# A decoder trunk in two streams: weight tiles shared in one stage of the first half instead of three

### What does this kernel compute?

```python
def swiglu(x, w_in, w_out):
    g, u = jnp.split(x @ w_in, 2, axis=-1)
    return (jax.nn.silu(g) * u) @ w_out

def trunk(x, ...):
    for layer in range(DEPTH):
        x = layer_norm(ALPHA * x + 0.5 * swiglu(x, ffn1...), ...)
        if layer % 2 == 0:
            m, s = retention_mixer(x, pos, ret_states[j], ...)
        else:
            m, cb, h = rglru_mixer(x, conv_states[j], lru_states[j], ...)
        x = layer_norm(ALPHA * x + m, ...)
        x = layer_norm(ALPHA * x + 0.5 * swiglu(x, ffn2...), ...)
```

### What was edited?

One constant. It is read by `shared`, by `tile_of` through it, and by the planner, which sets the lead from it.

```diff
-SHARED = 3
+SHARED = 1
```

### What does the profiler show before the change?

The page is one execution under the profiler, slowest core; times in us unless marked ns, Lnnn a source line. Parts: engine busy times, 40 slices in busy tenths (PEclk is TensorE's granted clock), DMA queues, the critical chain, the costliest instruction groups (busy, mean ns, idle before and its releaser), DMA issues.

```text
span 3027.7 us, 47249 instructions; the slowest of 8 cores (2985.1 to 3027.7 us)
## 1 busy us (share of the span) xinstructions
PE 2888.7 (95%) x16105; PEld 1371.8 (45%) x16416; DVE 1422.2 (47%) x2378; ACT 1114.4 (37%) x1645; POOL 397.9 (13%) x521
## 2 busy tenths in 40 slices
PE   6999899979999999989999999999999999999997
PEld 3444444434444444434444444444444444444453
DVE  1224565762352267554424434564442244775733
ACT  1213444442232164643323332443233135446522
POOL 2001222100001033330000010100000001414300
PEclk9999999989999999988899999999999999999998
DMA  9865367748899999998867833334434434433541
GB/s 200 202 163 130 97 174 189 192 121 213 211 222 223 251 254 200 221 234 218 250 211 215 257 126 125 126 119 150 140 129 144 145 136 134 145 111 123 172 161 60
DMA packets 169974, 521.61 MB, mean 172 GB/s; under 512 B 18576, under 2 KB 21520, under 8 KB 169488
## 3 DMA queue, kind: packets, MB, share of 16 engines
q1 hardware_dynamic: 106112, 353.80, 34.7%
q0 software_dynamic: 28816, 97.66, 21.0%
q10 hardware_dynamic: 34816, 67.12, 6.8%
HBM read 475.96 MB, written 140.20 MB: 204 GB/s over the span
## 4 chain that ended last, share of the span: by engine, by line
PE 85%; DMA 4%; DVE 4%; issue 3%; ACT 2%; POOL 0%; DVEq 0%; SPq 0%; ACTq 0%; POOLq 0%
PE ps L1173 84%; DVE s_xa L1829 1%; DMA s_wb<-wts 1%; DMA s_regC<-sret 1%; DVE s_xa L1833 1%; DMA s_xa<-xT 1%; PE ps L1177 1%; DMA wbf<-s_wb 1%; ACT s_regC L1581 1%; DVE s_reg L1833 1%; DVE s_reg L1829 1%; DMA ret_s<-s_regC 1%; ACT L1581 1%; ACT s_reg L1581 0%; DVE s_reg L1843 0%
## 5 line engine op out<-in xcount | busy, mean ns | idle before, releaser
L1173 PE MATMUL ps<-s_xb,s_wb 128*128 128x512 bf16 x7125 | 1640.6, 385 | 68.6 <-ACT s_xb L1581 32.1
L1173 PEld LDWEIGHTS ps<-s_xb,s_wb 128*128 128x128 bf16 x7296 | 713.2, 99 | 928.6 <-issue 155.5
L1173 PE MATMUL ps<-s_reg,s_wb 128*128 128x512 bf16 x3760 | 863.1, 383 | 29.4 <-DVE s_reg L1829 10.8
L1829 DVE TENSOR_TENSOR s_reg<-ps,s_reg 128x512 bf16<-128x512 f32 (+2 forms) x382 | 258.2, 681 | 926.2 <-PE ps L1173 813.0
L1581 ACT ACTIVATE s_reg<-ps 128x512 bf16<-128x512 f32 (+2 forms) x550 | 320.8, 592 | 925.6 <-PE ps L1173 919.3
L1173 PEld LDWEIGHTS ps<-s_reg,s_wb 128*128 128x128 bf16 x3856 | 375.1, 99 | 473.5 <-issue 63.3
L1833 DVE SCALAR_TENSOR_TENSOR s_xa<-s_xa,s_pder,ps 128x512 f32<-128x512 f32 x320 | 226.2, 743 | 201.0 <-PE ps L1173 159.7
L1581 ACT ACTIVATE s_xb<-s_xa,s_pder 128x512 bf16<-128x512 f32 x160 | 114.4, 720 | 365.8 <-DVE s_xa L1833 340.2
L2197 POOL DMA_DIRECT2D s_wb<-wts x185 | 99.6, 540 | 1053.8 <-PE ps L1173 828.1
L1581 ACT ACT_TABLE_LOAD x134 | 171.9, 1283 | 169.9 <-PE ps L1173 87.6
L1833 DVE SCALAR_TENSOR_TENSOR s_reg<-ps,s_ptab,s_reg 128x512 bf16<-128x512 bf16 (+3 forms) x184 | 126.7, 741 | 32.8 <-PE ps L1177 17.8
(11 more groups left out here) (107 smaller groups left out, 1531.5 us busy)
## 6 DMA issues: line engine op xcount, KB each, us to landing
s_wb<-wbf SPq DMA_DIRECT2D x433, 512.0 KB, 4.0
s_wb<-wts POOLq DMA_DIRECT2D x177, 512.0 KB, 9.2
wbf<-s_wb SPq DMA_DIRECT2D x177, 512.0 KB, 8.8
s_regC<-sret ACTq DMA_DIRECT2D x64, 512.0 KB, 7.0
ret_s<-s_regC ACTq DMA_DIRECT2D x64, 512.0 KB, 7.2
s_xa<-xT SPq DMA_DIRECT2D x16, 512.0 KB, 10.4
yT<-s_xa SPq DMA_DIRECT2D x16, 512.0 KB, 6.5
s_wb<-wbf SPq DMA_DIRECT2D x12, 416.0 KB, 3.2
```

What stands on the lines that cost most here:

```text
L1173: return e.matmul(out, lhs, rhs, start=start, stop=stop)
L1829: return e.tensor_tensor(out=out, in0=x, in1=y, op=op)
```

### How long did it take before?

| | before |
|---|---|
| time, median of 3 runs | 3028.16 us (3016.33 to 3032.72) |
| the profiled execution | 3029.51 us, span of its slowest core 3027.7 us |
| spans of the cores | 2985.1 to 3027.7 us |
| TensorE busy | 2888.7 us (95%), mean granted clock 0.975 |
| VectorE, ScalarE, GpSimd busy | 47%, 37%, 13% |
| HBM read, written | 475.96 MB, 140.20 MB |
| loads of a tile from `wbf` | 433 + 12, median 4.0 us to landing |
| cast loads of a tile (`wts`) | 177 listed, median 9.2 us |
| chain that ended last | PE 85%, DMA 4%, DVE 4%, issue 3%, ACT 2% |

### Faster or slower?

Run time went up by 0.75%.

The changed kernel takes 3038.23 us (median of 20 runs), the kernel before 3022.24 us (20 runs). The ratio is 1.0075, 95% interval 1.0050 to 1.0101: 0.75% slower, some 23 us. Some executions of either kernel are lengthened by a lower granted clock on one die; they are left out of the ratio, but are in the medians.

The account below looks back on a forecast made before the run. The prediction took TensorE to bound the kernel (2888.7 us busy of 3027.7). Costs of 20, 24 and 7 us, 51 us in all, against a gain of 34 us made plus 17 us: 3045 us, range 2990 to 3095.

Parts of the forecast that it names:

- TensorE bounds the kernel, full DMA engines are the danger: Whole kernel: TensorE busy 2888.7 of 3027.7 us; 65 added loads take about 101 us of all 16 DMA engines.
- Cost by capacity, 20 us over in the second feed-forward: Second feed-forward: 33 added loads need 51 us of DMA time, some 31 us are free, so 20 us stand over.
- The 34 MB: From retention to the second feed-forward: 65 added loads of 0.524 MB, priced at 2.97 us per MB.
- Retention had room: First layer's retention: DMA share 0.75, so the added loads there were expected to fit.
- The 31 us of room: Second feed-forward: slices already at a DMA share of 0.87, so some 31 us in 240 are free.
- One late weight tile, 24 us: One stretched tile load of 33 us, against a 9.2 us median, is exposed for about 24 us, PE's order being fixed.
- the 7 us of lowered clock after it: After the stall on a stretched tile load, a lowered granted clock costs TensorE some 7 us more.
- Gain of 34 us from the longer lead: From retention on, one stream's matmuls cover the other's layer norm; nearly all of 34 us idle and clock loss returns.
- The gap before the second feed-forward: Stage change: TensorE idles 17.5 and 5.3 us in two slices, plus some 11 us clock loss; nearly all expected back.
- The sum: Whole kernel: 51 us of cost against 34 us of gain, plus 17 us, giving 3045 us.
- The strongest way to the other side: Full DMA hides behind the ring of ten tiles, as at 1020 us; cost vanishes, gain stays, about 2994 us.

### Why the direction and the size were right, and the way there was not

**The main cause of the measured time.** The change makes 65 more tile reloads, 34 MB, in a stretch in which the DMA engines are nearly full (their share from 300 to 1020 us goes from 0.76 to 0.91). That stretches many transfers of the sample retention states (0.52 MB each, loaded and stored on ScalarE's queue) past the 12 us that each has before ScalarE, in its fixed order, must wait for it. ScalarE stops (149 us in that stretch, against 4.5 us before), the activations that empty TensorE's PSUM banks come late, and TensorE stands: 47.5 us for them, against 0.9 before. With the reloads cut to an eighth of their bytes and the order kept, the kernel took 2993.3 us, 0.39% faster than the kernel before. With all bytes kept and only the state waits loosened (a load has two states' time instead of one, and nothing waits for a store) it took 2994.5 us, 0.48% faster; the same edit on the kernel before changed nothing (ratio 1.0000). In ratios to the kernel before, the waits are worth 1.0075 - 0.9952 = 0.0123, about 37 us. By the two intervals that is some 28 to 46 us. The reloads' bytes are not behind every one of these stops: with the reloads cut, ScalarE still stood 79 us and one TensorE stall of 10.3 us stayed.

The Trainium skill, *DMA: Bandwidth & Descriptors*, section "Anatomy of one DMA — SWDGE (gpsimd) path", says that "any semaphore wait happens on the issuing sequencer before dispatch". That section is on GpSimd's path; on ScalarE's queue this case's trace agrees: 68.2 us of ScalarE's standing time lies between a state's copy and the issue of the next load, with a store's landing as what ended it.

**TensorE bounds the kernel, full DMA engines are the danger: right.** TensorE is busy 95% before and after, and the cost came in the stretch where the DMA share rose to 0.91.

**Cost by capacity, 20 us over in the second feed-forward: nearly right in place, not shown in size.** The 34 MB were exact. Retention had room in its middle (0.9 and 0.2 us idle in the slices from 360 to 480 us), but the stalls begin at its end, near 540 us. The 31 us of room were worked out from one slice's share of 0.87 for four; the four slices of the kernel before from 600 to 840 us have 0.46, 0.71, 0.91 and 0.87, which leaves 63 us of room, more than the 51 us added. With own tiles in the second feed-forward alone, the kernel took 3048.4 us, 1.4% more than before, with three slices there at a DMA share of 1.00 to 1.02. But bytes over capacity are not in themselves time: with state waits loosened the same bytes pass in a kernel that is faster than before.

**One late weight tile, 24 us: the step that failed.** The prediction had a stretched tile load exposed, and a clock lowered after it. It took the 33 us from one cast load of the kernel before. That load landed at 981.49 us, and there TensorE waited for it 0.84 us:

```profile
981.63 3.61 PE L1173 MATMUL ps<-s_reg,s_wb 128*128 128x512 bf16 x15 [0.84 <-DMA s_wb<-wts]
```

So the row that gave the price showed a long load already hidden, and the 7 us of lowered clock after it rested on no row. The trace of the changed kernel has no TensorE wait on a tile from 290 to 1020 us. The ring of ten places held: with the state waits loosened the reloads landed after 16.7 us at the median and cost TensorE 6.5 us in all. (With own tiles in the second feed-forward alone, tiles did come late, 17.7 us in 13 short waits.) What was exposed were the state transfers, with three buffers and 12 us, on the queue of an engine that has other work behind them: 149 us of ScalarE's stops, of which TensorE felt 47.5. The prediction counted the state traffic among the bytes and never asked who waits for it.

**Gain of 34 us from the longer lead: right in kind, too large.** The lead does cover layer norms: TensorE's waits on their output in 290 to 1020 us fell from 27.5 to 8.7 us. Freed of the new cost the changed kernel gains 10 us (reloads cut, against 3003.3 us) or 13.5 us (waits loosened, 2994.5 us against 3008.0 for the kernel before with the same edit). The gap before the second feed-forward mostly moved. With the state waits loosened its two slices are:

```profile
660.00:720.00 60.00, 50.85 (x254) 22.90 (x252) 29.87 (x53) 12.43 (x18) 4.23 (x8) 0.89 1.02 231
720.00:780.00 60.00, 55.49 (x268) 24.35 (x267) 37.33 (x62) 33.46 (x46) 1.58 (x3) 0.94 0.95 278
```

That is 13.7 us idle and, at granted clocks of 0.89 and 0.94, about 50.85 x 0.11 + 55.49 x 0.06 = 8.9 us lost to the clock: 22.6 us remain of the 34.

**The sum.** 51 - 34 = 17 us was forecast, 23 us measured. Both terms were too large, the cost (37 us by the loosened waits) by 14 and the gain (13.5) by 20, and the errors partly cancelled. That the total came within 6 us was luck: its largest term had the wrong mechanism.

**The strongest way to the other side**, full DMA engines whose loads hide behind the ring of ten, and 2994 us, was half true. The ring hid it; the states did not. With the state waits loosened the kernel took 2994.5 us.

How the cost divides can only be estimated. On core 7 of both kernels, from 300 to 1020 us, TensorE is idle 43.4 us before and 69.3 us after. Its granted clock is 0.97 before and 0.95 after, which makes 676.6 x 0.03 = 20 us and 650.7 x 0.05 = 33 us lost to the clock. So two thirds would be idle time and one third the clock; the clocks are rounded to 0.01, some 3 us each.

What stays open: why one stall of the new order needs no reload, and whether a real fourth state buffer would keep the gain of about 13 us. Neither was tried.

### What carries over to other kernels?

Before adding traffic to a stretch with nearly full DMA engines, list every transfer that something waits for, with its time to landing and the time it is allowed, and look first at the smallest margin: here weight tiles had ten buffers, the states three and 12 us. A wait for a transfer in the program of an engine that also serves TensorE holds up all its later work; it is found by asking what the engine named in TensorE's wait was itself waiting for. Move such a wait later, or give the transfer more buffers, before judging the change by its bytes. And before a long transfer is taken as the price of a stall, look at what the engine lost where it stands: here a load of 33 us had cost 0.84 us.

### What did the runs show of the hardware that was not expected?

- Transfers of 512 KB landed after 28.3 us (stores) and 23.2 us (loads) at the median on ScalarE's queue, with the DMA share at 0.96, when ScalarE waited for loads alone (46.3 us), and after 10.8 and 8.2 us, with a share of 0.91, when ScalarE waited for both (149 us) and so issued the next ones later.
- Copies from HBM to HBM took 10.2% of the engines' span for 67.12 MB that, as loads and stores, took 6.7%, and a kernel with them in place of its state transfers became 71 us slower although ScalarE no longer waited for them from one state to the next.
